# Projection matmuls of an mLSTM and convolution layer: all of the left half of the frames, then all of the right half

## The diff under test

The loop over the halves becomes the outermost one. The gaps stay at the same counts of matmuls; `rhs_ready(kk)` is called ahead of the first matmul of kk in the left half.

```diff
-        for kk in range(KT):
-            for w, x in ((WH, xh), (WH, xl), (WL, xh)):
-                for h in range(2):
-                    ms.append((kk, w, x, h))
+        for h in range(2):
+            for kk in range(KT):
+                for i, (w, x) in enumerate(((WH, xh), (WH, xl), (WL, xh))):
+                    ms.append((kk, w, x, h, i))
         cuts = [len(ms) * (g + 1) // (len(gaps) + 1) for g in range(len(gaps))]
-        for m, (kk, w, x, h) in enumerate(ms):
+        for m, (kk, w, x, h, i) in enumerate(ms):
             if m in cuts:
                 gaps[cuts.index(m)]()
-            if rhs_ready and m % 6 == 0:
+            if rhs_ready and h == i == 0:
                 rhs_ready(kk)
             last = pe.matmul(out[s][:, h, 0:H], w[:, s, kk, :], x[:, kk, h * H:(h + 1) * H],
-                             start=(m < 2), stop=(m >= len(ms) - 2))
+                             start=(kk == i == 0), stop=(kk == KT - 1 and i == 2))
```

## The program it belongs to

```python
hin = rmsnorm(x, g_pre_mix)
z = hin @ w_in                       # 1024 -> 8200 columns: q, k, v, gates, conv inputs
...                                  # mLSTM per head -> hm; depthwise convolution -> cv
merged = gm * (hm @ w_branch_m) + gc * (cv @ w_branch_c)
x = x + rmsnorm(merged @ w_out, g_post_mix)
hf = rmsnorm(x, g_pre_ffn)
hf = jnp.square(jax.nn.relu(hf @ w_ff1)) @ w_ff2     # 1024 -> 4096 -> 1024
x = x + rmsnorm(hf, g_post_ffn)
```

## The kernel as it stood

| | |
|---|---|
| median of three runs | 1366.24 us |
| the profiled execution, its span | 1366.3 us |
| TensorE (PE) busy | 1304.1 us, 95% |
| weight loads (PEld) busy | 1278.5 us, 94% |
| VectorE (DVE) busy | 747.2 us, 55% |
| ScalarE (ACT) busy | 410.9 us, 30% |
| share of PE in the chain that ended last | 90%, of it 76% from the matmuls of `gemm` |
| matmuls of `gemm` | 5040 with XH and XL as input, 2304 with GH and GL |
| waits of `gemm` for low inputs (XL; GL) | 13.3 us in 12 waits; 3.6 us in 6 |
| waits of `gemm` for low weights (WL) | 13.5 us in 7 |

### One profiled run, no edit

One profiled execution on the slowest core, in us unless ns is written; L12 is line 12 of the kernel. 1 busy time (PEld: TensorE's weight loads), 2 busy tenths in 40 slices (PEclk: granted clock), 3 DMA queues, 4 the chain that ended last, 5 costly groups with the idle time before them and its releaser, 6 DMA issues.

```text
span 1366.3 us, 22112 instructions
## 1 busy us (share of the span) xinstructions
PE 1304.1 (95%) x8736; PEld 1278.5 (94%) x8736; DVE 747.2 (55%) x1309; ACT 410.9 (30%) x584; POOL 56.5 (4%) x51
## 2 busy tenths in 40 slices
PE   3999999999999999999999999699999999999996
PEld 2999999989999999989999899699999999999996
DVE  3452359786967887879755542574234333323334
ACT  4432133223311331222136324333123113213342
POOL 1000000000000000200000000290000000000000
PEclk9999999999999999999999999789999999999998
DMA  7132152215222432223222242122222222222211
GB/s 205 61 117 73 56 167 71 86 63 152 71 78 80 135 86 78 62 78 92 78 78 62 71 142 81 31 63 77 78 66 73 83 71 77 77 77 62 75 35 77
DMA packets 192013, 114.28 MB, mean 84 GB/s; under 512 B 13743, under 2 KB 189063, under 8 KB 191922
## 3 DMA queue, kind: packets, MB, share of 16 engines
q1 hardware_dynamic: 170738, 93.00, 24.1%
q10 hardware_dynamic: 21184, 20.02, 4.6%
HBM read 98.79 MB, written 14.21 MB: 83 GB/s over the span
## 4 chain that ended last, share of the span: by engine, by line
PE 90%; DVE 3%; ACT 3%; issue 2%; DMA 1%; SPq 1%; ACTq 0%; DVEq 0%; POOL 0%
PE out L323 76%; PE bank L1345 10%; PE bank L1340 4%; DMA CV<-in_cache_conv 1%; DVE WK L866 1%; DVE XL L869 1%; DVE WL L278 1%; SPq L339 1%; ACT WK L500 1%; ACT CV L500 1%; PE out L1340 0%; ACT GH L500 0%; DVE WK L869 0%; ACT L500 0%; ACT WH L274 0%
## 5 line engine op out<-in xcount | busy, mean ns | idle before, releaser
L323 PE MATMUL out<-XH,WH 128*128 128x320 f32 (+1 forms) x1680 | 397.3, 318 | 14.9 <-DVE XL L869 9.3
L323 PE MATMUL out<-XH,WL 128*128 128x320 f32 (+1 forms) x1680 | 393.2, 315 | 0.0
L323 PE MATMUL out<-XL,WH 128*128 128x320 f32 (+1 forms) x1680 | 392.3, 315 | 0.0
L323 PEld LDWEIGHTS out<-XH,WH 128*128 128x128 f32 x1680 | 285.5, 191 | 19.0 <-issue 12.5
L323 PEld LDWEIGHTS out<-XH,WL 128*128 128x128 f32 x1680 | 286.7, 191 | 2.0 <-issue 1.3
L323 PEld LDWEIGHTS out<-XL,WH 128*128 128x128 f32 x1680 | 287.0, 190 | 0.9
L278 DVE TENSOR_TENSOR WL<-ST,WH 128x1024 fp32r<-128x1024 f32 x153 | 192.1, 1256 | 125.6 <-ACT WH L274 107.9
L869 DVE SCALAR_TENSOR_TENSOR CV<-WK,cwu,CV 128x512 f32 (+1 forms) x480 | 227.1, 542 | 0.4
L274 ACT ACTIVATE WH<-ST 128x1024 fp32r<-128x1024 f32 x153 | 161.3, 1054 | 186.9 <-PE out L323 183.2
L323 PE MATMUL out<-GH,WH 128*128 128x320 f32 x768 | 176.1, 310 | 6.0 <-DVE WL L278 4.6
L323 PE MATMUL out<-GL,WH 128*128 128x320 f32 x768 | 174.9, 309 | 0.0
(11 more groups left out here) (142 smaller groups left out, 589.1 us busy)
## 6 DMA issues: line engine op xcount, KB each, us to landing
ST<-in_w_in SPq DMA_DIRECT2D x65, 512.0 KB, 4.3
ST<-in_w_ff SPq DMA_DIRECT2D x64, 512.0 KB, 4.0
WK<-in_state_mlstm_C ACTq DMA_DIRECT2D x32, 256.0 KB, 2.8
o_C_sample<-WK ACTq DMA_DIRECT2D x32, 256.0 KB, 2.2
WK<-in_x_prompt SPq DMA_DIRECT2D x8, 512.0 KB, 5.8
ST<-in_w_branch_m SPq DMA_DIRECT2D x8, 512.0 KB, 4.7
ST<-in_w_branch_c SPq DMA_DIRECT2D x8, 512.0 KB, 4.0
ST<-in_w_out SPq DMA_DIRECT2D x8, 512.0 KB, 4.8
```

The source lines that it names most:

```text
L323: last = pe.matmul(out[s][:, h, 0:H], w[:, s, kk, :], x[:, kk, h * H:(h + 1) * H], start=(m < 2), stop=(m >= len(ms) - 2))
```

## Measured

Run time went up by 0.59%.

| | before | after |
|---|---|---|
| median | 1366.24 us (five runs, 1364.12 to 1369.18) | 1373.81 us (five runs, 1373.59 to 1379.81) |
| ratio after to before | | 1.0059, 95% interval 1.0038 to 1.0080 |
| span of the profiled execution | 1366.3 us | 1371.7 us |
| mean granted clock of that execution | 0.981 | 0.976 |

The change makes the kernel slower by 0.6%: 8.1 us by the ratio, 5.2 to 10.9 by its interval. The profiled execution of the changed kernel took 1373.81 us by the device time. First the head of its page and the waits of its matmuls (engine, line, waited for: us in total, times, longest us). This view counts matmuls alone; the waits in the table of the kernel before count those of the weight loads as well.

A forecast was written before the change was run, and what follows sets the result against it. TensorE was taken to bound the kernel, its projection matmuls keeping their pace; hand-off terms of 1.8 + 0.6 + 0.6 + 0.2 + 3.4 = 6.6 us led to a forecast of 1372.5 us, range 1367 to 1378.

The forecast's parts named there:

- the pace of the other tiles stays as it was: MLP projection matmuls keep 146.6 ns each; left unknown whether 24 in a row into one bank cost 1 ns each, 7.3 us.
- kk = 7, the last input tile, is wanted after 21 matmuls and not 42: First tile of a projection: the wait for kk = 7 comes earlier, with 27 matmuls behind it instead of 6.
- the MLP's second projection and the output projection, 0.6 us each: MLP second projection: 0.5 us wait, 0.1 restart, in three of four passes, 1.8 us; output projection: same chain, 0.6.
- MLP, first projection, 3.4 us: First tile: some 15 of the last 27 matmuls at 0.267 us, 12 at 0.1465; tile ends near 901.6, costing 3.4 us.
- the 1.7 that the prediction gave for full clock: MLP first projection, first tile: cost of 1.7 us instead of 3.4 if the matmuls ran at full clock.
- Convolution branch, 0.6 us: First tile: kk = 7 starts at 753.91, tile ends at 757.9, next could start at 757.27; cost 0.6 us.
- mLSTM branch, 0.2 us: First branch tile: the wait comes earlier, but low weights held the next tile anyway; cost 0.2 us.
- The sum: All priced hand-offs together: 1.8 + 0.6 + 0.6 + 0.2 + 3.4 = 6.6 us.
- the two branch terms: First tiles of the convolution and mLSTM branches, priced at 0.6 and 0.2 us.
- TensorE has nearly no slack behind those places: Behind the priced hand-offs TensorE has nearly no idle time that could absorb the 6.6 us.

## Looking back

### Why the prediction held in its time and missed in two terms

The main cause of the slowdown: where a projection begins on an input that is still being made, TensorE used to spread the 48 matmuls of the first output tile over the arrival of the eight input tiles (`kk` in the code), 6 for each, and had 6 left once the last had landed. With the left half first it uses 3 for each, waits longer between them, and has 27 left at the end (in the mLSTM branch, whose only wait is at kk = 6, 30 and not 12). Twelve of the 153 tiles have such waits. With the old order put back in those 12 tiles alone the kernel takes 1.0004 of the time before (0.9989 to 1.0018); with the new order in those 12 alone, 1.0048 (1.0027 to 1.0070); the change as a whole gives 1.0059 (1.0038 to 1.0080). The cost has two parts of about equal size: the matmuls that are left over, and the clock, which fell to 1.2 GHz, or stayed there longer, around the longer waits. With 48 extra matmuls that kept TensorE at work through the three longest groups of waits, the ratio was 1.0024 (1.0011 to 1.0037): the same three tiles lengthened by 2.5 us and not 7.8, so of 9.8 us at all seven places 5.3 are the clock's.

Point by point:

- That the pace of the other tiles stays as it was, though 24 matmuls in a row now go into one bank: right. In the MLP it is 146.8 ns each against 146.6, and with the new order in the other 141 tiles alone the cost was gone (ratio 1.0004).
- That kk = 7, the last input tile, is wanted after 21 matmuls and not 42, and so waits for low inputs (the low parts of the split float32 values) appear at the MLP's second projection and the output projection, 0.6 us each: right in place and near in size. Measured 0.47 to 0.49 in three passes of the MLP, none in the fourth, as forecast, and 0.61 at the output projection. The forecast let the MLP's tile start at 1059.7; its first matmul starts at 1059.87, which takes 0.17 us off the wait.
- MLP, first projection, 3.4 us: right in mechanism, a little small; 4.2 measured. Some 15 of the last 27 matmuls were taken to run at 1.2 GHz. In the trace the last input's matmuls start at 895.63, the starts behind it stay 0.267 us apart until 900.6, so that 19 matmuls are slow, and the next tile starts at 902.05, where 901.6 was forecast. With the waits filled by extra matmuls the same tile cost 1.9 us, near the 1.7 that the prediction gave for full clock.
- Convolution branch, 0.6 us, and mLSTM branch, 0.2 us, for the first tile of each: this is the step that failed. Both took the matmuls behind the wait at 2.4 GHz, and the thought that a slower clock follows from longer waits was applied to the MLP alone. In the mLSTM branch one wait of 0.75 us had become one of 3.39; the granted clock then was 0.79 over 8 us, and the tile cost 1.5 us. In the convolution branch four waits of 0.5 to 0.9 us came in a row, the clock was 0.74 over 6 us, and the tile cost 2.1. With the waits filled the same two cost 0.0 and 0.6: what was forecast for full clock.
- The sum: 6.6 us were forecast, which makes 1372.8 (1372.5 was given), and the two traces show 9.6 at these places. The medians differ by 7.6. Why the medians differ by less than the places add up to is shown only in part. Some of it may be chance in a single trace: with the old order put back in the waiting tiles, one execution showed the clock low just behind the same two branch tiles, with pauses no longer than in the kernel before, and lost 1.4 and 1.5 us. Some is a small gain in the tiles of the loop over heads, 0.4 us over 23 of them in each of three traces with the new order there and 0.03 in the one without; its cause was not looked for. That 1372.5 came within 1.3 us of the measured 1373.81 is therefore partly luck: the two branch terms were 2.8 us too small in the traces, and the median rose by 2 us less than the places add up to.
- That TensorE has nearly no slack behind those places: right. Of what was lost at each, 0.1 us at most was given back in the next tile.

The Trainium skill, page "TensorE: Matmul & The Clock Gate", section "HAM oscillation — how this bites in real kernels", describes matmul groups that each start at the low clock because the engine waited for data between them; its waits were for transfers and lasted some 3 to 5 us. The trace of the changed kernel agrees at the MLP's first tile: a granted clock of 0.50 from 881 to 898 us with seven waits of 0.4 to 1.5 us in the tile, and 1.00 behind the last of them when the waits were filled with matmuls. Here, then, much shorter waits, for VectorE, went with the low clock; in the convolution branch it fell with waits of 0.5 to 0.9 us.

The same page of the Trainium skill says in its section "Part 1: The HAM clock gate (the "warmup" mystery)" that the number of slow matmuls at the start of a kernel differs from run to run. The clock differs between runs here as well: its mean over a run lies between 0.977 and 0.984 in the 24 runs of the kernel before. How much of that is the start, these means do not show.

### What to carry to other kernels

In a tile whose input arrives piece by piece, do all the work that a piece allows as it arrives; a loop order that is free elsewhere leaves most of the tile behind the last piece. Price such a wait twice: by the matmuls left behind it, and by what some of them cost more at 1.2 GHz if TensorE has paused (here 0.12 us each for some 10 to 20 of them), and do so at every such place, not only where the clock was already low. Where a clock term decides, look at more than one execution, since one trace may show a drop or not at the same pause.

### What the runs showed of the hardware

- Alternating between two banks or staying in one for 24 matmuls of 320 columns made no difference to the pace: 7.01 to 7.04 us for 48 in the MLP's tiles from 955 to 1228 us, in both orders, where no input is awaited.
- 48 extra matmuls in the waits made the changed kernel faster: the ratio to the kernel before fell from 1.0059 to 1.0024, with the mean granted clock at 0.981 and not 0.976. Its twelve runs took 1367.95 to 1373.69 us, the five without the extra matmuls 1373.59 to 1379.81.
- The same pause, 2.42 and 2.43 us at the same tile, was followed by a granted clock of 0.78 over 7 us in one execution and 1.00 in another; the two kernels had the same order in the tile that waits and a different one in the tiles around it.
